# Three low halves of the up-projection's weights computed on GpSimd instead of VectorE

## The edit

GpSimd's program gets three subtractions, for the pieces numbered 1, 3 and 5 in that order, behind its last sum of squares of `mix`; VectorE's program keeps those of pieces 2 and 4 between the tiles of x1. ScalarE's copies stay where they are.

```diff
                 st.leave(7)
             pool.tensor_tensor(acc2[:, 0, :], acc2[:, 0, :], acc2[:, 1, :], ALU.add).then_inc(acc_done, 1)
 
+            for c in (1, 3, 5):
+                split(Q_MLP, 0, c)
+
             pool.wait_ge(rms_mm, 2)
@@
                 x1_part(t)
                 x1_sum(t)
                 x1_lo(t - 1)
-                if t in (4, 7, 8, 11, 12):
-                    ahead(Q_MLP, 0, {4: 1, 7: 2, 8: 3, 11: 4, 12: 5}[t])
+                if t in (8, 12):
+                    ahead(Q_MLP, 0, {8: 2, 12: 4}[t])
             x1_lo(NT - 1)
```

## The computation

```python
x = x + rmsnorm(mix, norm_post_mix[i])                                   # x1
hid = jnp.square(jax.nn.relu(rmsnorm(x, norm_pre_mlp[i]) @ w_up[i]))     # w_up: 2048 x 8192
x = x + rmsnorm(hid @ w_down[i], norm_post_mlp[i])
```

## The kernel as it stood

| what | value |
|---|---|
| median of three runs | 1800.94 us |
| the profiled execution: its time / its span | 1800.39 us / 1798.8 us |
| TensorE busy | 1779.2 us, 99% of the span |
| VectorE busy | 1088.6 us, 61% |
| ScalarE busy | 770.2 us, 43% |
| GpSimd busy | 453.2 us, 25% |
| 875 to 905 us: TensorE / VectorE / ScalarE / GpSimd busy | 28.65 / 29.21 / 18.74 / 0.00 us |
| granted TensorE clock | 1.00 |

### Its profile

How to read it: one execution, slowest core, us unless ns; L and a number is a source line. 1 busy time by engine, 2 the same in 40 slices (tenths; PEclk the granted TensorE clock), 3 DMA queues, 4 the chain that set the end, 5 groups by cost and what they waited for, 6 DMA issues and landing times.

```text
span 1798.8 us, 34945 instructions
## 1 busy us (share of the span) xinstructions
PE 1779.2 (99%) x13213; PEld 1746.5 (97%) x13213; DVE 1088.6 (61%) x2004; ACT 770.2 (43%) x1139; POOL 453.2 (25%) x352
## 2 busy tenths in 40 slices
PE   8999999999999999999999999999999999999998
PEld 7999999999998898899899999999999999999998
DVE  5577887999788787865875333443434434344444
ACT  6443435555356565633443333333333333333442
POOL 1577776777651122222100000000000000000132
PEclk9999999999999999999999999999999999999999
DMA  8665554555545555564335444444444454444442
GB/s 252 176 189 153 145 157 139 149 152 153 153 144 165 161 177 163 163 215 152 117 123 166 156 140 140 157 156 155 140 140 153 156 158 140 140 151 158 154 143 87
DMA packets 287354, 278.42 MB, mean 155 GB/s; under 512 B 11639, under 2 KB 284767, under 8 KB 286385
## 3 DMA queue, kind: packets, MB, share of 16 engines
q1 hardware_dynamic: 249112, 247.87, 45.4%
q10 hardware_dynamic: 36496, 21.77, 4.1%
q0 software_dynamic: 1648, 7.43, 1.3%
HBM read 261.25 MB, written 17.22 MB: 155 GB/s over the span
## 4 chain that ended last, share of the span: by engine, by line
PE 94%; ACT 2%; DVE 2%; DMA 0%; issue 0%; ACTq 0%; SPq 0%; DVEq 0%
PE ps L1804 28%; PE ps L1806 28%; PE ps L1805 28%; PE ps L1863 1%; PE ps L2087 1%; PE ps L1865 1%; PE ps L1864 1%; PE ps L2060 1%; PE ps L2037 1%; PE ps L2131 1%; PE ps L2132 1%; PE ps L2133 1%; DMA xn<-in_x_prompt 0%; DVE mix L1671 0%; ACT wgt L988 0%
## 5 line engine op out<-in xcount | busy, mean ns | idle before, releaser
L1804 PE MATMUL ps<-ahi,whi 128*128 128x320 f32 x2304 | 717.8, 312 | 0.0
L1806 PE MATMUL ps<-ahi,wlo 128*128 128x320 f32 x2304 | 711.9, 309 | 0.0
L1805 PE MATMUL ps<-alo,whi 128*128 128x320 f32 x2304 | 711.8, 309 | 0.0
L677 ACT ACTIVATE whi<-raw 128x1024 fp32r<-128x1024 f32 (+1 forms) x467 | 479.5, 1048 | 448.6 <-PE ps L1806 382.9
L1205 DVE TENSOR_TENSOR wlo<-raw,whi 128x1024 fp32r<-128x1024 f32 x347 | 424.2, 1245 | 242.4 <-ACT whi L677 239.7
L1804 PEld LDWEIGHTS ps<-ahi,whi 128*128 128x128 f32 x2304 | 432.5, 188 | 1.7
L1805 PEld LDWEIGHTS ps<-alo,whi 128*128 128x128 f32 x2304 | 432.6, 188 | 0.5
L1806 PEld LDWEIGHTS ps<-ahi,wlo 128*128 128x128 f32 x2304 | 432.5, 188 | 0.0
L1804 PE MATMUL ps<-hhi,whi 128*128 128x320 f32 x1016 | 314.3, 309 | 0.0
L1806 PE MATMUL ps<-hhi,wlo 128*128 128x320 f32 x1016 | 313.9, 309 | 0.0
L1805 PE MATMUL ps<-hlo,whi 128*128 128x320 f32 x1016 | 313.9, 309 | 0.0
(11 more groups left out here) (316 smaller groups left out, 1626.3 us busy)
## 6 DMA issues: line engine op xcount, KB each, us to landing
raw<-in_w_in SPq DMA_DIRECT2D x144, 512.0 KB, 3.7
raw<-in_w_up SPq DMA_DIRECT2D x128, 512.0 KB, 4.5
raw<-in_w_down SPq DMA_DIRECT2D x128, 512.0 KB, 4.5
raw<-in_w_out SPq DMA_DIRECT2D x64, 512.0 KB, 3.8
h<-in_state_ssm ACTq DMA_DIRECT2D x16, 512.0 KB, 4.9
out<-hout ACTq DMA_DIRECT2D x16, 512.0 KB, 3.2
x_transposed<-xt ACTq DMA_DIRECT2D x1, 2560.0 KB, 10.1
xr<-x_transposed POOLq DMA_DIRECT2D x1, 2560.0 KB, 9.9
```

Source lines behind the costliest of these rows:

```text
L677: act.activation(whi[:, kq, :, 0:width], raw[:, kq, :, 0:width], ACT.Copy).then_inc(hi_done, 1)
L1804: pe.matmul(out, wh, hi[:, kk, :], start=(kk == 0), stop=False)
L1805: pe.matmul(out, wh, lo[:, kk, :], start=False, stop=False)
L1806: last = pe.matmul(out, wl, hi[:, kk, :], start=False, stop=(kk == NT - 1))
```

## Timing with the edit

The edit hardly moved the run time (+0.19%).

The changed kernel takes 1804.31 us (median of 17 runs, 1802.90 to 1804.85), the kernel before 1800.68 us in the same comparison (1800.48 to 1800.97). The ratio is 1.0019, 95% interval 1.0012 to 1.0025: 3.6 us slower, by 0.19%. The changed kernel's times fall into two groups with nothing between them, six from 1802.90 to 1803.46 us and eleven from 1804.24 to 1804.85 us; their medians are 1803.16 and 1804.51 us. The profiled execution took 1803.14 us, so it is of the lower group.

What follows compares the result with a forecast made beforehand. The prediction took VectorE to set TensorE's pace in x1's up-projection stage: three moves at 1.2 us each, 3.5 us, less 0.3 us for idle gaps, put 3.2 us on 1800.9, giving 1804.1 us, range 1801.9 to 1805.6.

Steps and rivals of the forecast that it cites:

- three subtractions of 1.13 us come off VectorE's chain: Where TensorE multiplies x1's tiles by W_up's first columns, VectorE sets the pace; its chain was to lose 3.4 us.
- At most 1.9 us could be won: In that stage twelve tiles took 23.7 us and need 21.8 us at TensorE's pace, so about 1.9 us at most.
- a pace of 1.82 us a tile: TensorE's pace without waits, taken from the four tiles between its last wait's end at 897.78 us and 905.05 us.
- GpSimd holds VectorE back for nearly the whole length of a subtraction: Beside x1's two-input operations, each GpSimd subtraction of 2.42 us was to cost VectorE about 2.3 us.
- Net 3.2 us on TensorE's end: Three moves at 1.2 us each before TensorE's last wait, 3.5 us, less 0.3 us, called a loss of 3.2 us.
- The 0.3 us taken off for VectorE's idle gaps: Deduction from the 3.5 us loss on VectorE's chain, for the little time VectorE idles there.
- Nothing behind the stage gives it back: After this stage TensorE is busy to the end, so the whole 3.2 us was to reach the kernel's time.
- a later start: The first GpSimd subtraction falls ahead of tile 0's low half, so TensorE was to start the stage later; no separate size.
- The way to a clear loss: GpSimd's reads cost their full 2.42 us each and ScalarE's late copies add another microsecond of stall: 1805.7 us.

## Review

### Why the prediction was right

The main cause of the measured 3.6 us is that GpSimd's subtractions hold VectorE, which set this stage's pace: three instructions of VectorE with two SBUF inputs grew from 0.55, 0.55 and 0.41 us on the chain of waits to 2.32, 2.60 and 2.62 us. They are a low half, a sum and a product of x1, the input of the up-projection, and TensorE waits for the low halves. With three subtractions added on GpSimd that nobody used, and nothing taken off VectorE, the kernel took 1806.74 instead of 1800.64 us. With the three subtractions made by neither engine it took 1798.10 us, and with GpSimd filling memory instead of subtracting, 1798.21 us. The Trainium skill says the same on its page "SBUF — State Buffer", section "Who interferes with whom": an instruction of VectorE with two SBUF inputs contends with a GpSimd instruction that reads SBUF, not with one that only writes it. The Trainium skill adds in the same page's section "Summary: rules for kernel authors" that the second of the two to issue is fully blocked until the first finishes. The traces agree on each point: subtractions of 2.55 to 2.69 us on GpSimd each held the instruction that VectorE began behind them by 1.8 to 2.2 us, until 0.35 us after their end, and VectorE's operations beside a fill kept their 0.55 us. A second, smaller cause adds to it: TensorE's clock, worth about 1.3 us in eleven of the 17 runs.

Point by point:

- *TensorE waits for VectorE here, and three subtractions of 1.13 us come off VectorE's chain.* Right. Without them on either engine TensorE waits only for its first tile.
- *At most 1.9 us could be won.* Mis-sized: 2.5 us, by the kernel in which neither engine makes the three low halves. The forecast took a pace of 1.82 us a tile from a stretch that begins with a restart of TensorE after a wait, a matmul of 0.39 us; TensorE's own pace is 1.77 us a tile, and the restarts go as well.
- *GpSimd holds VectorE back for nearly the whole length of a subtraction, about 2.3 us.* Right in kind, somewhat too high. The excess was 1.77, 2.05 and 2.21 us, 6.0 us in sum instead of 6.9: 0.71, 0.35 and 0.29 us of GpSimd's instruction had passed before VectorE's began.
- *Net 3.2 us on TensorE's end.* That term was too high for the mechanism it stood for. The chain has 6.0 us more and 3.4 us less, 2.6 us net, and the six faster runs of the changed kernel, one of which was traced and kept its clock, have a median of 1803.16 us, 2.5 us over 1800.68 us. The 0.3 us taken off for VectorE's idle gaps has no counterpart: in the profiled execution VectorE has none from its first low half to TensorE's last wait.
- *Nothing behind the stage gives it back.* Right: TensorE leaves the stage 2.82 us later, and the span is 2.7 us longer (1801.5 instead of 1798.8 us).
- *Left out: TensorE's granted clock.* The first subtraction falls ahead of the first tile's low half, which was foreseen as a later start. What wasn't foreseen is that the idle time, 2.7 instead of 0.9 us, costs clock as well. Of three traced executions of the changed kernel, one of 1804.48 us shows a granted clock of 0.50 (1.2 GHz) for some 3.3 us behind it; in those of 1803.14 and 1803.17 us it did not fall in the stage. With eight more products that nobody uses on TensorE in the idle time, all ten runs took 1802.91 to 1803.56 us. So the clock adds about 1.3 us to eleven of the 17 runs, and it sets the median. That the forecast of 1804.1 us came as near to 1804.31 us as it did is in part luck: a net term taken 0.7 us too dear stood in for a clock loss of 1.3 us in two thirds of the runs.
- *The way to a clear loss: holds of the full 2.42 us each, and ScalarE's copies, which wait for TensorE to release weights, adding a microsecond of stall.* Half of it happened. In the execution with the fallen clock the copy came at 884.06 us, and VectorE stood 0.99 us behind it, the microsecond that was named. At full clock the copy was late too, 882.75 instead of 881.51 us in the kernel before, but VectorE did not wait. As the holds were shorter, the median stayed within 0.2%, only just (0.19%): the eleven slower runs have a median of 1804.51 us, 0.21% over the kernel before.

That the eleven slower runs are always this fall of the clock is shown by one trace and by the products on TensorE that remove it, not by a trace of every run. Why the clock fell in some executions and not in others with the same idle time stays open.

### What to carry to other kernels

Before moving work from a pressed VectorE to an idle GpSimd, look at what both read: if both read SBUF and VectorE's instructions have two SBUF inputs, as here, the move costs VectorE most of GpSimd's duration (here about 2.0 us) in place of its own (1.13 us), although the profile shows GpSimd as free. Read a VectorE instruction that has grown by a neighbour's length as a wait: its busy time stays high while the engine behind it starves. And if the start of a matmul stage moves, the filler products that kept TensorE at work until then have to be counted anew: eight more of them took the changed kernel's median from 1804.31 to 1803.13 us.

### What the runs showed of the hardware that was not expected

Whether the same 2.7 us of idle time costs TensorE its clock differs from one execution to the next of one program: 1803.17 us with a granted clock of 1.00 and 1804.48 us with 0.50 for some 3.3 us. In the kernel with subtractions added on GpSimd that nobody used, the clock kept 1.00 behind the first wait of 2.69 us, but fell to 0.54 from 892 to 894 us and 0.61 from 894 to 896 us, behind a wait of 2.11 us. That cost nothing, because VectorE set the pace there: TensorE's last wait came later by just the 6.19 us that VectorE had lost.

In the kernel before, GpSimd's subtractions run beside VectorE's long convolution without holding it. Its timelines of GpSimd and VectorE:

```profile
263.69 7.16 POOL L511 TENSOR_TENSOR wlo<-raw,whi 128x1024 fp32r<-128x1024 f32 x3
```

```profile
262.78 7.10 DVE L1367 SCALAR_TENSOR_TENSOR ps<-vx,par,ps 128x256 f32<-128x256 f32 x24
```

Twenty-four instructions take 7.10 us, 0.30 us each, with GpSimd subtracting beside them for 6.2 us of it; another 24, from 246.48 us on, with GpSimd subtracting for 4.8 us, take 7.10 us too. Their second tensor lies in PSUM, the memory that TensorE writes to, so they read one tensor from SBUF. The same subtraction on GpSimd that is free there costs about 2 us beside the operations that make x1.
